# A four-layer block kernel: RWKV outputs moved between the delta rule's substitution steps, key normalisation moved into the RWKV inverse

## The diff under test

In both layers: (1) `qkss` moves into base step 11 of the RWKV inverse, and the latents' transposes (`cT`) to its "VT" stage. (2) Between the inverses only the first `Ur`, the decay groups, the state `T0` and the decay totals are left; the products behind `Yr` and the second `r` and `Ur` go before and between the base steps of the delta rule's inverse. The four query up-projections (`uq`) go there too; the head transposes and the MLA scores move from the base steps to behind them. (3) The callback's calls of `warm` before and in the delta rule's inverse go from 8 to 31 products per layer: 11 before the first base step, one after each of the 15, and 5 later. (4) The delta rule's matrices lie in the weight slab of the second output projection, whose load waits until they are used; the first level's matrix is formed behind base step 12.

```diff
                 def fill_inverse(what, n):
-                    if what == "base":
+                    if (what, n) == ("VT", 2):
+                        latents_T()
+                    elif what == "base":
                         fill({-1: 3, 4: 1, 8: 1, 10: 1, 12: 1, 14: 1}.get(n, 0))
...
+                        if n == 11:
+                            pe.wait_ge(*at("gdn_squares_ready", L))
+                            for i in range(3):
+                                b = open_(("qkss", L, i))
+                                close(mm(view(ps, b, (1, 512)), cc(C_BLK, P), view(R, GP + i * 512, (1, 512)), start=True, stop=True), ("qkss", L, i))
...
+                rwkv_unit(0)
+                for g in range(2):
+                    decay_group(g)
+                rwkv_state()
+                decay_totals()
+                for g in range(2, 4):
+                    decay_group(g)
                 pe.wait_ge(*at("qk_normed", L))
...
                 up_steps = mla_up()
-                for _ in range(4):
-                    next(up_steps)
...
-                SCORES = {("base", 10): 0, ("base", 12): 1, ("Y", 0): 2, ("Z", 0): 3, ("Y", 1): 4, ("Z", 1): 5}
-                PROBS = {("Z", 0): 0, ("Zhalf", 0): 1, ("Y", 1): 2, ("Z", 1): 3, ("VT", 2): 4, ("Z", 2): 5}
+                UPS = {2: 1, 5: 1, 6: 1, 7: 1, 8: 2, 9: 2, 10: 1, 11: 1, 12: 1, 13: 1}
+                HEADS = {("base", 14): 2, ("Y", 0): 2, ("Yhalf", 0): 1, ("Z", 0): 1}
+                SCORES = {("Y", 0): 0, ("Yhalf", 0): 1, ("Z", 0): 2, ("Y", 1): 3, ("Z", 1): 4, ("VT", 2): 5}
+                PROBS = {("Zhalf", 0): 0, ("Y", 1): 1, ("Z", 1): 2, ("Zhalf", 1): 3, ("Z", 2): 4, ("X", 2): 5}
...
-                WARM = (("base", -1), ("base", 14), ("Z", 0), ("Y", 1), ("Z", 1), ("VT", 2), ("Z", 2), ("X", 2))
+                WARM = (("Z", 0), ("Y", 1), ("Z", 1), ("VT", 2), ("Z", 2))
 
                 def mla_between(what, n):
-                    if what == "base" and n >= 0:
-                        next(up_steps, None)
-                        if n >= 8:
-                            next(heads, None)
+                    if (what, n) == ("base", -1):
+                        warm(4, "long")
+                        for d in range(2):
+                            rwkv_out(0, d)
+                            warm(2, "long")
+                        rwkv_rhs(1)
+                        warm(2, "long")
+                    if (what, n) == ("base", 1):
+                        rwkv_unit(1)
+                    if what == "base" and n in (3, 4):
+                        rwkv_out(1, n - 3)
+                    if what == "base":
+                        warm(1, "long")
+                    if what == "base":
+                        for _ in range(UPS.get(n, 0)):
+                            next(up_steps)
+                    for _ in range(HEADS.get((what, n), 0)):
+                        next(heads)
...
                 signal("base_ready", tag, 0)
...
-                level_matrix(0)
+                if st == "r":
+                    level_matrix(0)
...
+                    if (st, k) == ("g", 12):
+                        level_matrix(0)
...
+                if key[0] == "out" and key[1] >= 2 and key[2] == 1:
+
+                    sp.wait_ge(*at("intra_masked", key[1], 0))
+                    sp.wait_ge(*at("intra_backward_masked", key[1], 0))
+                    sp.wait_ge(*at("bank_full", "Y", ("g", key[1]), 2, 1))
```

The new functions that these lines call (`rwkv_unit`, `rwkv_state`, `rwkv_out`, `decay_totals`, `latents_T`) hold the products that stood in the loop over the two chunks between the inverses:

```diff
+                def rwkv_out(n, d):
+                    c, tag = (n, 1 - n)[d], ("r", L, d)
+                    pe.wait_ge(*at("bank_read_by_scalar", "Ur", tag, n))
+                    b = open_(("Yr", tag, n), "five")
+                    for h in range(4):
+                        o = view(ps, b + h * 64, (1, 64))
+                        if n == 1 and h % 2 == 0:
+                            from_state(b, d, c, h, 1)
+                        mm(o, m4(d, c, h, 1), view(R, RU + d * 256 + h * 64, (1, 64)), start=n == 0, stop=False)
+                        ins = mm(o, m4(d, c, h, 3), vn(c, h), start=False, stop=n == 0 or h % 2 == 1)
+                    close(ins, ("Yr", tag, n))
...
```

More of the change, by code:

```diff
@@ L128 @@
 RF, RT0 = 0, 1792
-GM, GKD = GP, GP + 1536
+GKD = GP + 1536
 GPT, XTG = _w, _w + 3072
-GLT, GV64, GV16 = _w + 6144, _w + 7680, _w + 8448
+GLT, GV64 = _w + 6144, _w + 7680
 DEC = RM4 + 2048
@@ L156, in __init__ @@
         self.NS = 2 * H
-        self.M, self.LT, self.ST, self.XT = (GM, GLT, P, XTG) if g else (RM4, RM4 + 4096, 512, XTR)
+        self.LT, self.ST, self.XT = (GLT, P, XTG) if g else (RM4 + 4096, 512, XTR)
         self.QT = self.XT
-        self.A, self.X, self.TMP, self.VT16 = (self.XT + 256 * H + n * 64 * H for n in range(4))
+        self.M, self.A, self.X = (0, 3072, 3456) if g else (RM4, XTR + 256 * H, XTR + 320 * H)
+        self.TMP, self.VT16 = (MIXB + 512, MIXB + 1728) if g else (XTR + 384 * H, XTR + 448 * H)
+        self.ROWS = GP if g else XTR
         self.V64, self.P64, self.Y64 = (GV64, GLT, GLT + 768) if g else (MIXB + 512 * n for n in range(3))
-        self.V16 = GV16 if g else RV16
+        self.V16 = MIXB + 1536 if g else RV16
         self.VTX, self.VX, self.Pk, self.Yk = (GKD, GKD + 384, GC + 1536, GC + 1920) if g else (RKX + 256 * n for n in range(4))
     def row(self, k):
-        return self.QT + (k % 4) * 60 * self.H
+        return self.ROWS + (k % 4) * 60 * self.H
 PAIRS = {"g": Pairs("g"), "r": Pairs("r")}
@@ L339, in program, with pair_view @@
         slot_of = {key: n % SLOTS for n, (key, _) in enumerate(plan)}
+        SC = slot_of[("out", 2, 1)] * SLAB
+        assert slot_of[("out", 3, 1)] * SLAB == SC
+        def pair_view(st, off, *dims, **kw):
+            return view(slabs, SC + off, *dims, **kw) if st == "g" else view(R, off, *dims, **kw)
         turn, held = dict.fromkeys(RINGS, 0), {}
@@ L979, in decay_group @@
                         for d in range(2):
-                            ins = mm(view(ps, b + i * P, (1, P)), view(hn, (d * 6 + 3 * (e % 2) + i) * P, (1, P)), cc(C_TRI + d * P, P),
+                            steps = view(hn if e < 2 else slabs, (0 if e < 2 else SC) + (d * 6 + 3 * (e % 2) + i) * P, (1, P))
+                            ins = mm(view(ps, b + i * P, (1, P)), steps, cc(C_TRI + d * P, P),
                                      start=d == 0, stop=d == 1)
@@ L1020, in rwkv_rhs @@
                             pe.wait_ge(*at("bank_read_by_vector", "T0", tag))
-                        b = open_(("r", tag, n))
+                        b = open_(("r", tag, n), "short" if n == 0 else "five")
                         for h in range(4):
@@ L1026, in rwkv_rhs, with latents_T @@
                         close(ins, ("r", tag, n))
+                def latents_T():
+                    for t in range(T):
+                        transposes(("cT", L, t), [view(R, LOW + t * 376 + 24, (1, P)), view(R, LOW + t * 376 + 152, (1, 64)),
+                                                  view(R, LOW + t * 376 + 216, (1, P))], "a", [at("latents_ready", L)])
                 def fill_inverse(what, n):
-                    if what == "base":
+                    if (what, n) == ("VT", 2):
+                        latents_T()
+                    elif what == "base":
                         fill({-1: 3, 4: 1, 8: 1, 10: 1, 12: 1, 14: 1}.get(n, 0))
@@ L1041, in _, with rwkv_unit @@
                 invert(("r", L), "r", fill_inverse)
-                for n in range(2):
-                    chunks = ((0, n), (1, 1 - n))
-                    for d, c in chunks:
+                def rwkv_unit(n):
+                    for d, c in ((0, n), (1, 1 - n)):
                         tag = ("r", L, d)
                         pe.wait_ge(*at("bank_read_by_scalar", "r", tag, n))
-                        b = open_(("Ur", tag, n))
+                        b = open_(("Ur", tag, n), "short" if n == 0 else "five")
                         for h in range(4):
@@ L1051, in _ @@
                         close(ins, ("Ur", tag, n))
[L1052 to L1079, removed]
@@ L1080, in _, with rwkv_state @@
-                    for d, c in chunks:
+                def rwkv_state():
+                    for d, c in ((0, 0), (1, 1)):
                         tag = ("r", L, d)
-                        pe.wait_ge(*at("bank_read_by_scalar", "Ur", tag, n))
-                        b = open_(("Yr", tag, n))
+                        pe.wait_ge(*at("bank_read_by_scalar", "Ur", tag, 0))
+                        pe.wait_ge(*at("bank_read_by_scalar", "BKn", tag))
+                        b = open_(("T0", tag))
@@ L1084, in _ @@
                         for h in range(4):
[L1085 to L1096, removed]
@@ L1098, in _ @@
-                for t in range(T):
-                    transposes(("cT", L, t), [view(R, LOW + t * 376 + 24, (1, P)), view(R, LOW + t * 376 + 152, (1, 64)),
-                                              view(R, LOW + t * 376 + 216, (1, P))], "a", [at("latents_ready", L)])
```

(171 more changed lines are left out.)

32 lines of the change are left out of this document (17 added, 15 removed).

## The computation

```python
def second_block(x, positions, norm_g, w_in, ...):
    for layer in range(DEPTH):                      # DEPTH = 2, SEQ = 256, D_MODEL = 1024
        h = rms_norm_2(x, norm_g[layer])
        cols = split_columns(h @ w_in[layer])
        y_gdn = gdn_branch(cols, ...)               # gated delta rule, 6 heads of 64, both directions
        y_mla = mla_branch(cols, positions, ...)    # softmax attention, 6 heads
        y_rwkv = rwkv7_branch(cols, ...)            # RWKV recurrence, 4 heads of 64, both directions
        mix = jnp.concatenate([y_gdn, y_mla, y_rwkv], axis=-1)
        mix = mix * jax.nn.silu(cols['gate'])
        x = x + mix @ w_out[layer]
    return rms_norm_2(x, final_norm_g)

# delta rule, inside a chunk (q and k are l2-normalised per head before it):
    a_mat = beta[..., :, None] * jnp.einsum('nhcid,nhcjd->nhcij', k, k) * d_strict
    sol = lax.linalg.triangular_solve(a_mat, rhs, left_side=True, lower=True, unit_diagonal=True)
# RWKV, per token:
    sa = jnp.einsum('nhij,nhj->nhi', s, -kk_t)
    s = s * w_t[:, :, None, :] + sa[..., None] * b_t[:, :, None, :] + v_t[..., None] * k_t[:, :, None, :]
    y = jnp.einsum('nhij,nhj->nhi', s, r_t)
```

## Where the time went without the edit

| what | before |
|---|---|
| median of three runs | 1300.81 us (1296.86 to 1304.73) |
| profiled execution: its own time, its span | 1295.21 us, 1293.3 us |
| TensorE busy | 1229.6 us, 95% of the span |
| VectorE busy | 749.8 us, 58% |
| ScalarE busy | 345.8 us, 27% |
| GpSimd busy | 51.9 us, 4% |
| mean granted TensorE clock | 0.992 |

### One profiled run, no edit

The page is one execution under the profiler, slowest core; times in us unless marked ns, Lnnn a source line. Parts: engine busy times, 40 slices in busy tenths (PEclk is TensorE's granted clock), DMA queues, the critical chain, the costliest instruction groups (busy, mean ns, idle before and its releaser), DMA issues. The chain is left out here.

```text
span 1293.3 us, 18494 instructions
## 1 busy us (share of the span) xinstructions
PE 1229.6 (95%) x7285; PEld 878.4 (68%) x7285; DVE 749.8 (58%) x1467; ACT 345.8 (27%) x748; POOL 51.9 (4%) x92
## 2 busy tenths in 40 slices
PE   6999999999999999999999999999899999998997
PEld 5877549995447674699844478657566686575683
DVE  3254466775352145676743549875884378848872
ACT  2253312120012144121100222333441232434422
POOL 1100000000000000000000000200300000203000
PEclk9999999999999999999999999999999999999999
DMA  9731105454553431354544433310010632300000
GB/s 297 255 121 66 65 15 209 168 181 150 190 186 125 145 130 66 131 194 137 192 176 151 177 116 129 130 67 2 1 51 1 205 139 80 131 2 1 2 2 33
DMA packets 65853, 149.25 MB, mean 115 GB/s; under 512 B 2097, under 2 KB 8135, under 8 KB 65767
## 3 DMA queue, kind: packets, MB, share of 16 engines
q1 hardware_dynamic: 62432, 141.63, 31.0%
q0 software_dynamic: 1216, 3.52, 1.0%
q10 hardware_dynamic: 2119, 2.91, 0.9%
HBM read 146.95 MB, written 1.07 MB: 114 GB/s over the span
## 5 line engine op out<-in xcount | busy, mean ns | idle before, releaser
L1366 ACT ACTIVATE region<-banks 128x384 f32<-128x384 f32 (+8 forms) x159 | 77.0, 484 | 304.1 <-PE banks L442 105.0
L442 PE MATMUL banks<-hnT,weight_slabs 128*128 128x256 f32 x576 | 126.6, 380 | 3.4 <-DVE hnT L1841 3.4
L442 PEld LDWEIGHTS banks<-hnT,weight_slabs 128*128 128x128 f32 x576 | 108.8, 190 | 20.1 <-DVE hnT L1841 4.1
L494 PE MATMUL banks<-weight_slabs,region 128*128 128x512 f32 x256 | 115.1, 592 | 0.0
L494 PEld LDWEIGHTS banks<-weight_slabs,region 128*128 128x128 f32 x256 | 48.5, 190 | 60.3 <-issue 60.3
L494 PE MATMUL banks<-region 128*128 128x512 f32 x192 | 87.6, 592 | 0.0
L1824 DVE TENSOR_TENSOR region<-weight_slabs 128x1024 f32<-128x1024 f32 x32 | 39.2, 1225 | 80.3 <-PE banks L494 76.4
L1824 DVE TENSOR_TENSOR region<-region 128x256 f32<-128x256 f32 (+23 forms) x160 | 75.7, 473 | 17.1 <-ACT region L1711 12.0
L1982 DVE TENSOR_TENSOR region<-banks,region 128x128 f32<-128x128 f32 x40 | 11.7, 292 | 117.8 <-PE banks L609 91.2
L1824 DVE TENSOR_TENSOR region<-weight_slabs,region 128x1024 f32<-128x1024 f32 x64 | 78.2, 1221 | 1.1
L1322 POOL TENSOR_TENSOR region<-region,consts 128x240 f32<-128x240 f32 (+24 forms) x60 | 34.4, 599 | 957.1 <-DVEq L1833 934.2
(11 more groups left out here) (363 smaller groups left out, 2050.7 us busy)
## 6 DMA issues: line engine op xcount, KB each, us to landing
weight_slabs<-in_mlp_w SPq DMA_DIRECT2D x32, 2048.0 KB, 8.7
weight_slabs<-in_w_in SPq DMA_DIRECT2D x10, 2048.0 KB, 7.8
weight_slabs<-in_od_w_in SPq DMA_DIRECT2D x6, 2048.0 KB, 8.1
weight_slabs<-in_ev_w_in SPq DMA_DIRECT2D x4, 2048.0 KB, 11.1
weight_slabs<-in_w_out SPq DMA_DIRECT2D x4, 2048.0 KB, 8.4
weight_slabs<-in_ev_w_out SPq DMA_DIRECT2D x2, 2048.0 KB, 8.0
weight_slabs<-in_od_w_out SPq DMA_DIRECT2D x2, 2048.0 KB, 7.7
weight_slabs<-in_w_in SPq DMA_DIRECT2D x2, 2016.0 KB, 7.5
```

Of the source, the lines that this page charges most:

```text
L442: ins = mm(view(ps, b + i * S, (1, S)), view(slabs, o + k * width + c0, (1, P)), view(hnT, k * S, (1, S)), start=k == 0, stop=k == KC - 1)
L494: ins = mm(view(ps, b, (1, 512)), view(R, act + k * st, (1, P)), view(w, wt + k * step_, (1, 512)), start=n == 0 and k == 0, stop=n == 7 a ...
L1366: say(A(dst, view(ps, b, *(dims or ((1, n),)), np_=np_), ACT.Copy, scale=scale), read("scalar", *key))
```

## Expected

The prediction took TensorE's own work as the bound: 20 us of added products less 12 us won by the moves, +8 us per layer, +16 us for two, so 1300.8 + 16 = 1317 us, 1302 to 1328 us 8 times in 10.

## On the chip

The edit cost 2.0% of the run time.

The changed kernel takes 1325.96 us (median; 1323.59 to 1334.68) where the kernel before took 1301.77 us in the same comparison: a ratio of 1.0202, 95% interval 1.0143 to 1.0261. It is slower by about 25 us.

What follows compares the result with a forecast made beforehand.

Steps and rivals of the forecast that it cites:

- Main cause: Delta rule's inverse, both layers: 23 added products per layer mostly lie on TensorE's path; net +8 us per layer.
- Where the products stand: Eleven ahead of the first base step, few us of pause; fifteen between steps with TensorE about 34 us, VectorE about 20.
- The earlier Gram products: Work taken out from between the inverses lets the Gram products start some 16 us before 1169.12.
- what the moves win back: From 1140 to 1238, second changed layer: at most 8.7 us idle plus 3.3 us low clock, 12 us per layer.
- The sum: Per layer, 20 us of added products less 12 us from the moves: +8 us, +16 us for two layers.
- The products' side: 23 more 512-column products per layer, pipelined about 0.87 us each: 20 us of TensorE time.
- Some idle may stay: Caveat beside the sum: idle time that remains makes the kernel longer; no size given.
- a little shorter: RWKV inverse: its own idle may take up the latents' transposes, shortening the time a little; no size given.
- the stretch that the sum did cover: The 98 us from 1140 to 1238 of the second changed layer, TensorE busy 89.3 us; net +8 us per layer.
- The strongest other way, 1280 us: Added products fall into longer pauses, earlier Gram products win some 10 us per layer; faster by over 0.5%: 0.11.

## Review

### Why the prediction was right or wrong

**Main cause: right.** The prediction said that the repeated products run on TensorE's path and cost more than the moves gain. Shown: with the products put back to eight per layer and all moves kept the kernel took 1287.25 us, where with 31 it took 1325.96 us; the ratios to the kernel before, 0.9894 and 1.0202, stand 3.1% or 40 us apart (31.7 us between the spans of the two profiled executions, at nearly the same mean granted clock). The moves alone make the kernel about 1% faster; the products turn that into 2% slower. Added to the kernel before without any move, the 23 products per layer made it 1323.82 us, 1.8% slower.

**Where the products stand: right.** The prediction expected only a few us of pause ahead of the first substitution step and TensorE to be the longer engine between the steps (34 us against VectorE's 20). Measured after the change: TensorE busy 18.60 of 18.60 and 32.70 of 32.70 us there, VectorE 8.68 and 15.63 us. With eight products and all moves only 0.4 and 1.6 us of TensorE's time in these stretches were idle.

**The earlier Gram products: right.** Some 16 us were forecast; the Gram products start 9.9 us behind the first `Ur` instead of 28.2 us, and the wait moved to VectorE, 7.21 us ahead of the first step.

**The step that failed: what the moves win back.** The sum set 20 us per layer for the products against 12 us per layer for the moves, which was all the idle time and all the cost of the low clock between the first `Ur` and the end of the delta rule's inverse: 40 - 24 = 16 us, and about 25 us came. The products' side held: 32 to 40 us measured for 40. The moves' side did not: with eight products kept, the moves won 12 us over both layers by the medians (1299.59 to 1287.25 us) and 14 us by the ratio, where 24 were granted (8 us in the profiled executions, from the first wait inside the RWKV inverse of L = 2 to the end: 463.3 us before, 455.6 us with the moves). "Some idle may stay" stood in the prediction, but at nothing in the sum.

The larger part of the shortfall is idle time and low clock that came back behind the steps, where the head transposes and scores now stand. With the moves and eight products TensorE still idled 5.7 us of L = 3 in that stretch, where it was 8.1 us before: less between the steps (1.6 us for 4.7), more behind them (3.7 us for 2.0). In the changed kernel the idle time of L = 3 fell from 8.1 to 3.2 us and the clock's cost stayed at 3.3 and 3.2 us (the low shares times their stretches), so 5 us were won; in L = 2 it was 6.4 us.

The smaller part is the RWKV inverse ahead of that stretch. The sum took it as unchanged or "a little shorter", because the latents' transposes would fit into its idle time. The traces show it 3.7 us longer in L = 2 and 4.4 us in L = 3. TensorE's timeline of the RWKV inverse in L = 3 after the change (L1062 is the sums of squares that were moved in, L446 the latents' transposes, L945 the late-gate products, L1077 the first `Ur`):

```profile
1125.36 2.79 PE L1062 MATMUL banks<-region,consts 128*128 128x512 f32 x6
1127.99 0.32 PE L844 MATMUL banks<-region,consts 128*128 128x48 f32 x2
...
1135.62 1.11 PE L855 MATMUL banks<-region 64*64 64x16 f32 x32
...
1147.58 0.87 PE L446 MATMUL banks<-consts,region 128*128 128x128 f32 x6
1150.55 1.47 PE L879 MATMUL banks<-consts,region 64*64 64x64 f32 x32 [2.09 <-DVEq L1879]
1152.17 1.97 PE L888 MATMUL banks<-region 64*64 64x64 f32 x32 [0.16 <-DVEq L1879]
1154.07 2.66 PE L945 MATMUL banks<-weight_slabs,hnT 128*128 128x512 f32 x4
1156.66 1.15 PE L899 MATMUL banks<-region 64*64 64x64 f32 x32
1157.74 1.99 PE L945 MATMUL banks<-weight_slabs,hnT 128*128 128x512 f32 x4
1159.56 1.89 PE L1077 MATMUL banks<-region 128*128 128x64 f32 x16
```

And the same places before (L930 is the late-gate products, L1049 the first `Ur`):

```profile
1118.71 1.11 PE L840 MATMUL banks<-region 64*64 64x16 f32 x32
...
1130.67 1.98 PE L930 MATMUL banks<-weight_slabs,hnT 128*128 128x512 f32 x4
1133.64 1.47 PE L864 MATMUL banks<-consts,region 64*64 64x64 f32 x32 [0.99 <-DVEq L1833]
1135.27 1.15 PE L873 MATMUL banks<-region 64*64 64x64 f32 x32 [0.16 <-DVEq L1833]
1136.34 1.98 PE L930 MATMUL banks<-weight_slabs,hnT 128*128 128x512 f32 x4
1138.26 1.15 PE L884 MATMUL banks<-region 64*64 64x64 f32 x32
1140.86 2.48 PE L1049 MATMUL banks<-region 128*128 128x64 f32 x16 [1.46 <-ACT region L1595]
```

The sums of squares take 2.6 us (1125.36 to 1127.99) where TensorE had no pause; this work left the stretch behind and is no loss by itself. The transposes did fit into a wait, but they replace two late-gate products there, 0.87 us where 1.98 us stood, so the wait for VectorE grows from 0.99 to 2.09 us. Behind the longer wait the clock was lower: the product on L888 takes 1.97 us where the same one took 1.15 us before, and from 1150.50 to 1156.70 the granted clock was 0.72, against 1.00 at that place before. From this wait's end to the next level (1150.55 to 1156.66, before 1133.64 to 1138.26) that costs 1.5 us in L = 3, and 0.9 us in L = 2, where the clock was also 0.72. The two gate products behind it fill the wait of 1.46 us that stood ahead of the first `Ur` and cost 0.3 us. With the moves and eight products the wait in L = 3 was 2.10 us too, but the clock behind it stayed at 1.00: from the first level to the first `Ur` that kernel took 22.5 us, the changed one 23.9 us, the one before 22.2 us. Of the 8.1 us by which the inverse grew in both layers, 5.2 are thus work moved in, and some 3 are lost.

The parts add up: 3.7 + 4.4 us in this stage and 8.0 + 9.3 us in the stretch that the sum did cover make 25.4 us. The spans of the two profiled executions differ by 28.5 us; 3.3 us of that stand ahead of the first changed place in L = 2.

**That the covered stretch came out near the forecast, 17.3 us for 16, is luck:** two errors stand against each other. The moves were granted 12 us per layer and won 5 to 6 us of idle time and low clock there, and the sum left out that the sums of squares and the transposes, 3.5 us per layer, leave that stretch. Some 2 us per layer that the stretch gained beyond these stay open.

**One row was misread, without effect on the sum.** The prediction said that VectorE has more slack than TensorE except from 1170 to 1181 and from 1202 to 1238. By its rows the second exception is 1181 to 1202 (VectorE busy 16.60 us, TensorE 16.53); from 1202 to 1238 VectorE was busy 31.36 us and TensorE 34.31.

**The strongest other way, 1280 us,** had the products fall into pauses. It needed pauses for the products' 20 us per layer; with eight products only the 2 us named above were there. That its time is close to what the moves reach by themselves, 1287 us, is chance.

### What to carry to other kernels

A wait of one engine is no pause of another: before work is laid into it, ask whether the engine that gets the work was itself waiting there. Products that only keep the clock up cost less than their length while they replace idle time and low clock (here 12 of 20 us per layer), and most or all of it once other work has filled that time; so when real work is moved into pauses, take the filler out (here 32 to 40 us). Moved work has to be counted at both ends: the stage that takes it in can lose more than the work's own length if the work that covered a wait is pushed out (here 4.4 us for 2.6 us of work in L = 3, 1.5 us of the difference from the lower clock).

### What the runs showed of the hardware

The granted clock did not follow the length of the wait alone. In both layers of the changed kernel TensorE waits 1.44 us at the same place behind the steps, and then runs the same instructions. TensorE's timeline of the kernel after, first L = 2, then L = 3 (start, us, operation, the wait before it in brackets):

```profile
951.55 1.12 PE L437 MATMUL banks<-consts 128*128 128x512 f32 x2 [1.44 <-ACT region L1404]
952.61 0.88 PE L868 MATMUL banks<-region 64*64 64x16 f32 x24
...
1234.20 2.08 PE L437 MATMUL banks<-consts 128*128 128x512 f32 x2 [1.44 <-ACT region L1404]
1236.20 1.47 PE L868 MATMUL banks<-region 64*64 64x16 f32 x24
```

In L = 2 the product takes 1.12 us, at 2.4 GHz; in L = 3 it takes 2.08 us, at 1.2 GHz, and the granted clock from the end of the steps to the end of the inverse is 0.93 against 1.00, about 3 us. The wait of 2.09 us in the RWKV inverse of L = 3 is a second such pair: behind it the granted clock was 0.72 in the changed kernel, and behind the 2.10 us at the same place in the kernel with the moves and eight products it was 1.00. The Trainium skill says that activity lifts the array's clock and idleness lowers it ("TensorE: Matmul & The Clock Gate", What's actually happening). That agrees with the clock of 1.00 in the stretches in which TensorE was busy throughout; which of two equal waits lowers it could not be read from these rows.
